# Where the chunks of the conditioning product run: pieces moved between the gaps, the mixer's tail and one feed-forward loop

## What was changed

The number of pieces stays the same, 64. Pieces 24 to 26 and 56 to 58 now run in the second half of each layer's mixer, and all later ones move up by three. Every gap has 5 pieces ahead of x's sum; behind it gaps 0 to 3 have 3 and gap 4 has none. Gaps 2 and 4 lose 3 pieces ahead of the sum, and gap 2 gets 3 behind it. The input loop of layer 1's first feed-forward has 5 pieces, not 8. In the mixer two new homes M and N lie over the input operands; the transposes of the sample scores move behind the products with the cached state and into other PSUM banks, the copy that feeds `hmh[6:8]` moves behind the last of the three pieces, and the wait on `pnd` goes.

```diff
-HOMES = FIRST_HOMES + FFN_GAP + OUT_GAP + FFN_GAP + ["ada"] * 8 + FFN_GAP + OUT_GAP
-AT_GAP, AT_OUT, AT_FFN = {0: 16, 2: 32, 3: 48}, (24, 56), {3: 40}
+IN_TAIL = ["ada", "M", "N"]
+HOMES = FIRST_HOMES + FFN_GAP + IN_TAIL + OUT_GAP + FFN_GAP + ["ada"] * 5 + FFN_GAP + IN_TAIL + OUT_GAP[:5]
+AT_GAP, AT_TAIL, AT_OUT, AT_FFN = {0: 16, 2: 35, 3: 48}, (24, 56), (27, 59), {3: 43}
+BEHIND = {0: 3, 1: 3, 2: 3, 3: 3, 4: 0}
...
-STAGE = {"S0": (0, 1024), "S1": (2048, 3072),
+STAGE = {"S0": (0, 1024), "S1": (2048, 3072), "M": (0, 2560), "N": (1024, 3584),
...
-                        for p in range(AT_OUT[l] + 5, AT_OUT[l] + len(OUT_GAP)):
+                        for p in range(AT_OUT[l] + 5, AT_OUT[l] + 5 + BEHIND[n - 1]):
...
-                    ahead = 8 if n in AT_FFN else 0
+                    ahead = 5 if n in AT_FFN else 0
...
+                    if it == 1:
+                        piece(AT_TAIL[l])
...
                 out_weights(0)
+                sp.wait_ge(ev["gr"], 6 * l + 5)
+                piece(AT_TAIL[l] + 1)
                 sp.wait_ge(ev["sc0"], l + 1)
+                piece(AT_TAIL[l] + 2)
                 out_weights(1)
...
-                        body(it, 5 if it == 9 else None, (AT_FFN[n] + it,) if it < 8 else (), n if it == 0 else None)
+                        body(it, 5 if it == 9 else None, (AT_FFN[n] + it,) if it < 5 else (), n if it == 0 else None)
...
                 y_stats(n, 5)
-                front = 8 if n in WHOLE else 5
                 if p is not None:
-                    for i in range(front):
+                    for i in range(5):
                         partial(p + i)
                 if n < 3 * DEPTH - 1:
                     x_stats(n + 1)
                 if n in WHOLE:
                     turned(WHOLE[n])
                 if p is not None:
-                    for i in range(front, 8):
+                    for i in range(5, 5 + BEHIND[n]):
                         partial(p + i)
...
-                pe.wait_ge(ev["sexn"], 2 * (l + 1))
+                partial(AT_TAIL[l])
                 pe.wait_ge(ev["un"], 6 * (l + 1))
-                hold(pe)
-                for n in (0, 1):
-                    for g in (0, 1):
-                        c0 = (2 * n + g) * P
-                        nc.tensor.transpose(PS[:, 7, c0:c0 + P], SS[n][:, g, 0:WIN], ident)
-                        last = nc.tensor.transpose(PS[0:64, 6, c0:c0 + P], SS[n][:, g, WIN:192], ident)
-                last.then_inc(ev["pt"], 1)
-
...
-                pe.wait_ge(ev["pnd"], l + 1)
-                hold(pe)
                 for a in (0, 1):
+                    hold(pe)
                     for b in range(NB):
...
+                    if a == 0:
+                        partial(AT_TAIL[l] + 1)
                 last.then_inc(ev["obk"], 1)
+
+                pe.wait_ge(ev["sexn"], 2 * (l + 1))
+                pe.wait_ge(ev["scd"], 2 * (l + 1))
+                hold(pe)
+                for n in (0, 1):
+                    for g in (0, 1):
+                        c0 = (2 * n + g) * P
+                        nc.tensor.transpose(PS[:, 0, c0:c0 + P], SS[n][:, g, 0:WIN], ident)
+                        last = nc.tensor.transpose(PS[0:64, 1, c0:c0 + P], SS[n][:, g, WIN:192], ident)
+                last.then_inc(ev["pt"], 1)
+                partial(AT_TAIL[l] + 2)
...
-                pe.wait_ge(ev["scd"], 2 * (l + 1))
-                blocks(0, 0)
                 pe.wait_ge(ev["ptd"], 4 * l + 1)
                 pe.wait_ge(ev["oev"], 2 * (l + 1))
                 hold(pe)
...
                 last.then_inc(ev["ost"], 1)
 
+                blocks(0, 0)
+                hold(pe)
                 cached(1).then_inc(ev["pv"], 1)
...
+                act.wait_ge(ev["pt"], 4 * l + 1)
+                a_(PC, PS[:, 0, :], ACT.Copy)
+                a_(PN, PS[0:64, 1, :], ACT.Copy).then_inc(ev["ptd"], 1)
                 exps([SC0[:, h, :] for h in range(4, 8)], 4).then_inc(ev["exd"], 1)
+                act.wait_ge(s_part, AT_TAIL[l] + 4)
+                act.wait_ge(ev["cv"], l + 1)
+                a_(hmh[:, 6:8, :], z[:, Z_CC:Z_CC + 2, :], ACT.Copy).then_inc(ev["cst"], 1)
...
-                x_norm(3 * l + 2, 1, AT_OUT[l] + 6)
+                x_norm(3 * l + 2, 1, AT_OUT[l] + 6 if l == 0 else None)
```

More of the change, by code:

```diff
@@ L317, in trunk @@
                   "lv us un vm dsm s0n rot qk vtp vt sc scd ex exn pt ptd pv pvd ss ssd sex sexn spt sptd spv spvd "
-                  "cv cst mixl kvo exd at lbd lbe gs sc0 ob sn rp ssd2 sd ebq dec dsr rcs rch pnd sr").split():
+                  "cv cst mixl kvo exd at lbd lbe gs sc0 ob sn rp ssd2 sd ebq dec dsr rcs rch sr").split():
             ev[n] = sem("e_" + n)
@@ L861, in mixer @@
                 for n in (0, 1):
-                    last = mm(PS[64 * n:64 * n + 64, 7, :], va[:, 0, 64 * n:64 * n + 64], PT0[:, n, :],
+                    last = mm(PS[64 * n:64 * n + 64, 2, :], va[:, 0, 64 * n:64 * n + 64], PT0[:, n, :],
                               start=True, stop=True)
@@ L1124, in mixer @@
                 exps([SS[n][:, g, :] for n in (0, 1) for g in (0, 1)], 16).then_inc(ev["exd"], 1)
-                act.wait_ge(ev["cv"], l + 1)
-                a_(hmh[:, 6:8, :], z[:, Z_CC:Z_CC + 2, :], ACT.Copy).then_inc(ev["cst"], 1)
                 for n in (0, 1):
@@ L1129, in mixer @@
                     exps([SC1[n][:, t // 2, t % 2, :] for t in range(4)], 8 + 4 * n).then_inc(ev["exd"], 1)
-                act.wait_ge(ev["pt"], 4 * l + 1)
-                a_(PN, PS[0:64, 6, :], ACT.Copy).then_inc(ev["pnd"], 1)
-                a_(PC, PS[:, 7, :], ACT.Copy).then_inc(ev["ptd"], 1)
                 act.wait_ge(ev["ob"], l + 1)
@@ L1160, in mixer @@
                 a_(hmh[:, 4:6, :], z[:, Z_Q:Z_Q + 2, :], ACT.Copy).then_inc(ev["oh"], 1)
-                for blk, bank in ((1, 6), (0, 7)):
+                for blk, bank in ((1, 6), (0, 2)):
                     act.wait_ge(ev["pv"], 3 * l + 3 - blk)
```

## What the kernel has to compute

```python
mod = (jax.nn.silu(c) @ a_w + a_b).reshape(B, N_SUB, 3, D_MODEL)[:, :, :, None, :]

def modulate(y, i):
    return rms_norm(y, g_pre[i]) * (1.0 + mod[:, i, 1]) + mod[:, i, 0]
def residual(y, out, i, w):
    return y + w * mod[:, i, 2] * rms_norm(out, g_post[i])

x = residual(x, swiglu(modulate(x, 0), f_in[0], f_out[0]), 0, FFN_RES_WEIGHT)
mix, new_k, new_v, S_new, conv_new = mixer(modulate(x, 1), ...)
x = residual(x, mix, 1, 1.0)
x = residual(x, swiglu(modulate(x, 2), f_in[1], f_out[1]), 2, FFN_RES_WEIGHT)
```

## The kernel as it stood

| | |
|---|---|
| median of 3 runs | 1409.46 us |
| profiled execution, its own time | 1409.24 us |
| its span in the trace | 1407.4 us, mean granted clock 0.978 |
| TensorE busy | 1352.8 us, 96% of the span |
| VectorE, ScalarE, GpSimd busy | 679.0, 562.6, 85.0 us |
| pieces from `stage` homes (line 512) | 320 matmul records in 40.4 us |
| TensorE idle ahead of pieces, ended by their DMA | 7.8 us, 5 times |
| chain that ended last | TensorE 91% of the span, ScalarE 3%, DMA 2% |

### One profiled run, no edit

The page is one execution under the profiler, slowest core; times in us unless marked ns, Lnnn a source line. Parts: engine busy times, 40 slices in busy tenths (PEclk is TensorE's granted clock), DMA queues, the critical chain, the costliest instruction groups (busy, mean ns, idle before and its releaser), DMA issues.

```text
span 1407.4 us, 23299 instructions
## 1 busy us (share of the span) xinstructions
PE 1352.8 (96%) x10138; PEld 1248.3 (89%) x10138; DVE 679.0 (48%) x720; ACT 562.6 (40%) x704; POOL 85.0 (6%) x103
## 2 busy tenths in 40 slices
PE   5999999999999999999989999999999979999997
PEld 3899999969979699999959999997997849999996
DVE  3434344357864644443353434435687544444433
ACT  4433333353544633342353333424444445333331
POOL 0000000000450000000000000000036000000000
PEclk9999999999979999999999999999999889999999
DMA  9965656364217544456456554745540472444440
GB/s 368 355 225 182 216 198 250 144 253 142 98 33 280 190 149 149 149 183 254 152 211 215 183 210 147 265 146 192 194 150 32 157 283 91 149 149 149 176 154 38
DMA packets 50373, 255.44 MB, mean 181 GB/s; under 512 B 7022, under 2 KB 12014, under 8 KB 30062
## 3 DMA queue, kind: packets, MB, share of 16 engines
q1 hardware_dynamic: 50110, 253.08, 49.6%
q0 software_dynamic: 176, 1.09, 0.2%
HBM read 249.26 MB, written 4.89 MB: 181 GB/s over the span
## 4 chain that ended last, share of the span: by engine, by line
PE 91%; ACT 3%; DMA 2%; DVE 1%; issue 1%; SPq 0%; DVEq 0%; ACTq 0%
PE PS L500 27%; PE PS L501 26%; PE PS L502 26%; PE PS L512 3%; PE PS L550 2%; ACT hmh L1016 1%; DMA stage<-in_ada_w 1%; ACT sq L1016 1%; DMA z<-in_ada 1%; PE PS L700 1%; PE PS L681 1%; PE PS L723 1%; PE PS L824 1%; PE PS L814 1%; PE PS L646 0%
## 5 line engine op out<-in xcount | busy, mean ns | idle before, releaser
L500 PE MATMUL PS<-hmh,WHI 128*128 128x320 f32 x1856 | 579.2, 312 | 15.6 <-DVE hml L1310 14.4
L502 PE MATMUL PS<-hmh,WLO 128*128 128x320 f32 x1856 | 572.4, 308 | 0.0
L501 PE MATMUL PS<-hml,WHI 128*128 128x320 f32 x1856 | 572.3, 308 | 0.0
L1261 DVE TENSOR_TENSOR WLO<-raw,WHI 128x2048 fp32r<-128x2048 f32 (+1 forms) x148 | 365.5, 2470 | 398.0 <-ACT WHI L982 398.0
L982 ACT ACTIVATE WHI<-raw 128x2048 fp32r<-128x2048 f32 (+1 forms) x148 | 303.9, 2053 | 355.7 <-PE PS L502 353.1
L500 PEld LDWEIGHTS PS<-hmh,WHI 128*128 128x128 f32 x1856 | 349.0, 188 | 41.4 <-issue 31.3
L501 PEld LDWEIGHTS PS<-hml,WHI 128*128 128x128 f32 x1856 | 349.3, 188 | 0.3
L502 PEld LDWEIGHTS PS<-hmh,WLO 128*128 128x128 f32 x1856 | 349.1, 188 | 0.0
L500 PE MATMUL PS<-hhl,WHI 128*128 128x320 f32 x704 | 216.6, 308 | 0.0
L501 PE MATMUL PS<-hhl,WHI 128*128 128x320 f32 x704 | 216.5, 308 | 0.0
L502 PE MATMUL PS<-hhl,WLO 128*128 128x320 f32 x704 | 216.5, 308 | 0.0
(11 more groups left out here) (238 smaller groups left out, 886.5 us busy)
## 6 DMA issues: line engine op xcount, KB each, us to landing
raw<-in_w_in SPq DMA_DIRECT2D x88, 1024.0 KB, 4.8
raw<-in_w_out SPq DMA_DIRECT2D x32, 1408.0 KB, 5.9
stage<-in_ada_w SPq DMA_DIRECT2D x80, 512.0 KB, 7.8
ada<-in_ada_w SPq DMA_DIRECT2D x48, 512.0 KB, 4.8
raw<-in_m_in SPq DMA_DIRECT2D x20, 1024.0 KB, 4.8
raw<-in_m_out SPq DMA_DIRECT2D x8, 1024.0 KB, 4.7
z<-in_ada SPq DMA_DIRECT2D x3, 1024.0 KB, 12.9
big<-in_ada SPq DMA_DIRECT2D x2, 1024.0 KB, 19.4
```

Source lines behind the costliest of these rows:

```text
L500: mm(out, hi, rhi, start=first, stop=False)
L501: mm(out, hi, rlo, start=False, stop=False)
L502: return mm(out, lo, rhi, start=False, stop=last)
L1261: tt(WLO[:, slot, 0:width], raw[:, slot, 0:width], WHI[:, slot, 0:width].bitcast(F32), ALU.subtract).then_inc(s_lo[slot], 1)
```

## A guess before measuring

The prediction took TensorE, 96% busy, to set the time nearly everywhere. Gaps 4 and 2, the loop and the mixers' pieces summed to -13.5 us, or 1396; with 3 us counted for the clock it predicted 1393 us, range 1386 to 1402.

## On the chip

Change in run time: -1.4%.

The kernel after takes 1386.80 us (median of 4 runs, 1385.32 to 1393.37); the kernel before, beside it, 1406.03 us. The ratio is 0.9862, 95% interval 0.9834 to 0.9889: 1.4% faster. The profiled execution took 1386.58 us, with a span of 1384.8 us (1407.4 before) and a mean granted clock of 0.990 (0.978 before).

A forecast was written before the change was run, and what follows sets the result against it.

The forecast's parts named there:

- Gap 4: From y's sum to x's sum 16.04 us should become gap 0's 5.85, and x's sum gives 1.9 more: -12.1 us.
- Gap 2: From y's sum to x's sum 10.36 us should become 5.85: -4.5 us; three pieces behind the sum cost nothing.
- the loop with three pieces fewer: The feed-forward loop, bound by TensorE, loses three pieces: -3.0 us.
- The mixers: Six pieces added where TensorE is always busy: +6.1 us at full clock.
- the clock's term: Mixer tails at 1.2 GHz: dense pieces could bring back up to about 7 and 6 us; 3 us counted in all.

## Looking back

### Why the prediction was right

The forecast was 1393 us (1386 to 1402), faster by 13.5 us from moved work and some 3 more from the clock. The kernel went from 1406.03 to 1386.80 us (ratio 0.9862, 0.9834 to 0.9889): the direction is right, and the time lies inside the range by 0.8 us only, since one term was mis-sized by 8 us. That it lies inside is partly luck: by the stages of the traces the change itself gave 25.2 us, which from 1409.46 us would be 1384, and a start that was 2.6 us longer in the profiled execution, where nothing was changed, brought it back.

**Main cause.** Three things make the gain, all on TensorE, which is 96% busy. In a gap TensorE sums the squares of the output y, then multiplies pieces of the conditioning product, then sums the squares of x. The largest gain is in gap 4, between layer 1's mixer and its last feed-forward: -11.5 us from that gap to the next. Three conditioning pieces came late by DMA there (TensorE idle 2.41, 1.90 and 0.95 us ahead of them) and the clock fell to half speed on the way. With the loads of the last three pieces of gaps 2 and 4 taken out of the kernel before, and all products kept, x's sum began 8.43 instead of 16.04 us behind y's sum, the whole kernel took 0.9923 of its time (0.9893 to 0.9952), and 9.8 of the 11.5 us were back. Next come gap 2 and the feed-forward loop behind it, -7.8 us, and the two mixers, -3.4 and -2.6 us, where three pieces were added to each and the clock rose by more than they cost.

**Gap 4, forecast -12.1 us: right.** From y's sum to the first product of the next stage it took 26.93 us before and 14.82 after, -12.1; 11.5 remain at the next gap. Of this, x's sum gave 2.0 us (6.78 to 4.75), where the forecast had 1.9. The forecast took the 5.85 us of gap 0 as the model, and gap 4 became 5.96.

**Gap 2, forecast -4.5 us, and the loop with three pieces fewer, -3.0: right in size.** To x's sum 10.36 us became 5.85. The three pieces behind the sum fill a wait for the vector work (3.96 us before, 1.25 after); to the first product it is 19.33 against 15.11 us. The stage gave 7.8 us, and the two terms make 7.5: 4.2 up to the first product, 3.6 behind it. The second figure holds some clock as well, as the first 8 us behind the wait ran at 0.79 before and at 1.00 after, and no run took the loop by itself. The late loads of gap 2 are a small part: with them gone from the kernel before, the stretch to gap 3 was 0.5 us shorter.

**The mixers, forecast +6.1 us for the pieces and -3 for the clock: this step failed.** The pieces lie in each mixer's tail, from the sample-state product to the last attention product. They did cost about 1 us each, but the two tails became 2.4 us shorter each (23.2 to 20.8 us), so that the term was -4.9 and not +3.1. The step that failed is the size of the clock's term: the forecast counted 3 us of the up to 13 us that the half-clock stretches held, and about 11 came back, since all the tail ran at a granted clock of 1.00 instead of 0.71. Single rows show it: eight transposes took 1.91 us before and 1.04 after, the 16 products with the cached values 1.91 and 1.12, the four sums of squares 2.50 and 1.34. Each tail has 3.2 us of new work and still lost 2.4, so about 5.6 us came back in each.

**That it is the clock, and dense work that holds it.** With three piece-sized products that nothing reads put into each tail of the kernel before, in its old order, both tails took 20.5 us at a clock of 1.00, and the kernel was not slower for it (ratio 0.9972, 0.9946 to 0.9998). With the three products taken out of the kernel after, the tails fell back to 0.73 and 0.68 of the clock and 25.3 and 26.8 us, and the kernel took 1397.4 us (ratio 0.9946 to the kernel before, where the kernel after has 0.9862). The reordering of transposes and copies therefore shows no gain of time by itself. It makes room: the pieces of the tail are summed in PSUM bank 7, where the transposes stood. It also made a wait: without the first piece TensorE stood still for 1.52 us until VectorE had the recurrence state, against 0.53 us with it, so the pieces are partly free there. With all three pieces in one block further on, the clock was 0.54 for the 10 us ahead of and into the block, and the kernel took 1395.3 us: in that place they did not hold the clock. The Trainium skill has the mechanism in "TensorE: Matmul & The Clock Gate", section "What's actually happening": the throttled state is the default and activity releases it. The traces agree in that dense products raised the clock from 0.71 to 1.00 for the same tail; the busy share in the profile does not tell it, as the kernel before was busy for 14.00 of 14 us at 0.51.

**The half clock in gap 4.** Before, the clock was 0.91 from 1140 to 1146 us and 0.50 from 1146 to 1151, behind waits of 2.41 and 1.90 us. The section "HAM oscillation" of the same page of the Trainium skill says that a wait for DMA between groups of matmuls lets the throttle in again. This case agrees: with the late loads gone, the stretch from 1133 to 1141 us ran at 1.00, eight pieces and all.

**What stays open.** In the kernel before, the small products bring the clock down without a wait to speak of: TensorE stood still for 0.35 us in the whole of layer 0's tail of 23.2 us, the clock was 1.00 up to 411 us, through the 64 smallest products (2.04 us), and 0.51 for the 14 us behind it, without any idle time. What sets the moment of the fall was not tested. With the pieces gone or moved into one block, a wait of 1.52 us stands ahead of the small products and they ran at half clock from the start (3.59 us in layer 0); how much of that is the wait's was not separated. The profiled execution of the kernel after spent 2.6 us more than that of before ahead of gap 0, where the change does nothing; this is a difference between executions.

### What to carry to other kernels

Look at the granted clock of each stretch before you price work that is to move: a stretch that reads 98% busy at 0.71 of the clock took dense work at less than no cost here, spread among the small products; in one block, 8.5 us of the gain were gone (1395.3 against 1386.8 us). Background work ahead of a serial sum pays only as long as its loads are there; put the pieces whose home comes free last behind the sum, or into an earlier stage. Where a new order leaves a wait, a piece of such work belongs into it.

### What the runs showed of the hardware

Useless dense work can be free: 6 pieces of 1.07 us each, added to the kernel before, changed its time by a ratio of 0.9972 (0.9946 to 0.9998), because each tail became 2.7 us shorter in spite of 3.2 us of added work, so that some 5.9 us came back in each. What an idle stretch costs behind its end could be seen beside that. In the kernel after, a wait of 3.68 us stands at the end of gap 4; the clock is 0.50 from 1138 to 1142 us, and the products behind it take 0.47 us instead of 0.31. Gap 2 had the same before (a wait of 3.96 us, then 0.47 us); with three pieces in its wait 1.25 us of it are left, and in that execution the first products ran at 0.31 us. But the shorter wait does not always keep the clock. Over the six kernels' traces, the first 8 us behind the waits of 3.67 to 3.96 us at the ends of gaps 2 and 4 were below full clock in all nine cases (0.57 to 0.82); behind the waits of 1.25 to 1.27 us, in gaps 0, 2 and 3, they were at 1.00 in nine cases and at 0.79 in six, one of them gap 0 of the kernel after. So pieces behind the sum fill waiting time for sure, and give back clock in part of the executions. TensorE's timeline of gap 2 shows one such case, first before:

```profile
725.14 0.61 PE L500 MATMUL PS<-hmh,WHI 128*128 128x320 f32 x1 [3.96 <-DVE hml L1310]
725.54 0.47 PE L501 MATMUL PS<-hml,WHI 128*128 128x320 f32 x1
```

Then the same products after:

```profile
720.31 0.31 PE L508 MATMUL PS<-hml,WHI 128*128 128x320 f32 x1
```
